# A decoder layer on eight cores: new instruction orders for five engines, and eight search steps per tile in place of ten

### What does this kernel compute?

```python
def swiglu(h, w1, w3, w2):
    return (jax.nn.silu(h @ w1) * (h @ w3)) @ w2

x = x + 0.5 * swiglu(rms_norm(x, g1), ffn1_w1, ffn1_w3, ffn1_w2)      # d_ff 2816, d_model 1024
z = rms_norm(x, gm) @ w_in
q, k, v, qi, ki, wi, u, g_attn, g_pool = split(z)
q, k, qi, ki = ...                                     # norms of q and k, rotary embedding of all four
# attention, 8 heads of 64, one shared k and v: each query keeps the 256 causal keys
# with the highest index score
score = einsum('bqhs,bqh->bqs', relu(einsum('bqhd,bsd->bqhs', qi, ki)), wi)
_, sel = top_k(where(causal, score, -inf), 256)
p = softmax(q . k[sel] / 8);  y_attn = p . v[sel]
y_pool = multiscale_pool(u, pool_w, pool_b, pool_scale)   # trailing means over 2, 4, 8, 16 tokens
x = x + (sigmoid(g_attn) * (y_attn @ proj_attn) + sigmoid(g_pool) * (y_pool @ proj_pool)) @ w_out
x = x + 0.5 * swiglu(rms_norm(x, g2), ffn2_w1, ffn2_w3, ffn2_w2)
```

### What was edited?

The search takes 8 steps in place of 10: steps 0, 1, 3, 4, 6, 7 on ScalarE and 2, 5 on VectorE are left. The strings for TensorE, ScalarE, VectorE and GpSimd are new and so are the PSUM banks (the string for SyncE is the same). `SILU` has 12 zeros in place of 71. With the Tanh form taken as needing no switch, the order of Silu and Exp calls on ScalarE changes function 53 times in place of 29. The long strings are cut here to their first lines.

```diff
--- before.py
+++ after.py
-NIT = 10
+NIT = 8
 TOPK = 256
...
-SILU = {n: s == "1" for n, s in enumerate("11001111100001111000011111111110011101110011110000011111111111111100011111111111011111111100000000001110110000011101111111111111111111001110000000000000000011000011110000010110")}
+SILU = {n: s == "1" for n, s in enumerate("11110111111111111111111111111111111111110011111111111111111111111100111111111111111111111111001110111010111111111111111111111111111111111111111111111110011111111111111111111111")}
 ORDER = {
     "pe": (
-        "ddeeeeeeeeeeeeeeeeeeeeeeeeeeeeeeeeeeeeeeeeeeeeeeeeeeeeeeeeeeeeeeeeeeeeeeeeeeeeeleeeeeeeeeeeeeeeeeeeeeeeeeeeddeeeeeeeeeeeeeeeeeeeeeeeeeeeeeeeeeeegegeee"
...
+        "ddeeeeeeeeeeeeeeeeeeeeeeeeeeeeeeeeeeeeeeeeeeeeeeeeeeeeeeeeeeeeeeeeeeeeeeeeeeeeeeeeeeeeeeeeeeeeeeeeeeeeeeeeeeeeeeeeeeeeeedeeeeeeedeeeeeeeeeeeegeelgeeee"
...
     "act": (
-        "dddddddddEEEEEEEEEEEEEEgEEEEddEddddddlEEEggdggggggEgEEggggEddddgdgdEEddaggjjjEjjjEgjjdEajjjahjEjjkElffEafaEfjjffEEhhEafafEEkElhEahbfEEfbbfffbfbffhlhbk"
...
+        "dddddddddEEEEEEEEEEEEEEEEddEddEdEEEEddgdgdggggggglEgEgggEgddEEdggdddagddjgjEjjEjgjjjEEjajajhEjjjElfEfadEfafjkfEjEfhfEhaaEEklhhEEabEfbEfbffbfhbffkblbhh"
...
     "dve": (
-        "ddddddddddddddddeeEeEegegggeggeggeggeggEeggEeggEeggEeggegfeeeEeEefEeEeeeedddddddddeeeeeegeggggggggegegegggeegagjdgjjejjjjeajffaehjjjjjjEeEeafkafkeejje"
...
+        "ddddddddddddddddeeeeggEegegggeeggggegeegeeeeeeggegeggggeggeededeededfddedededeggggfggegggeggggeegegajjgjgejdejajjjjfajejeefheajfjeafekekjfjjaefhheaffe"
...
     "pool": (
-        "eeeedeeeeeeeeeeeeeeeeeedddddddeeeegeegedeegeeeggggggegeegegeggeededdddddeadeaaeggeaaeaeeeaeaaeeaaeaeaaeebeebeeebeeebbbeeegggegggeggeeeggeeeeaaeaeeaaae"
...
+        "eeeedeeeeeeeeeeeeeedeededeeegdedededeeeegegegedgggeeggegggeeggeeddddedddeaaaedeegagaeeaeeaaeaeeaeaaaeeaebeebeeebeeebbbeeggegggggeegeegegeeeaeaaeeaaaee"
...
 BANKS = (
-    "012345670123456701234567012345670123456701234567102345671230456712034576123405734621057346273104526731045267104635257103271027465310473514260374263471"
...
+    "012345670123456701234567012345670123456701234567012345363701245671324051326470156430165423051754762305427340516723160457621345047051326740527135610456"
...
 )
```

More of the change, by code:

```diff
@@ L312 @@
 ORDER = {
     "pe": (
-        "ddeeeeeeeeeeeeeeeeeeeeeeeeeeeeeeeeeeeeeeeeeeeeeeeeeeeeeeeeeeeeeeeeeeeeeeeeeeeeeleeeeeeeeeeeeeeeeeeeeeeeeeeeddeeeeeeeeeeeeeeeeeeeeeeeeeeeeeeeeeeegegeee"
-        "eeeggeggeeeeeeeeeeggeeeaggjjjdeeeegejeeedeeajjahjeeeeeeekeeleeeeeaaeeeejeeeeeheeheeeeeaeaekeeeeeeekelheeeeeeaehbekeeeeeebbeeeeeeeeeeeebbeeeeeekeeheeee"
-        "lhebekhebeeeeeeeekeeebkeeheeeeeeehekeekgeegeeeeeeeeggggeeeeeeeeeeggeeeeeggaejjjejjeeeeggjeejeeaejaejeejgeejegjeeeeeaeejaeeeejeejeeejejeeeeeaaeeljgejee"
@@ L317 @@
[L317 to L324, removed]
@@ L325 @@
-        "ekeekhheeeekekhheeeekkcccciiiicciiiiiiiiiiiiddeeeeeeeeeeeeeeeeeeeeeeeeeeeeeeeeeeeeeeeeeeeeeeeeeeeeeeeeeeeeeeeeeeeeeeeeeeeeeeeeeeeeeeeeeeeeeeeeeeeeeeee"
+        "ddeeeeeeeeeeeeeeeeeeeeeeeeeeeeeeeeeeeeeeeeeeeeeeeeeeeeeeeeeeeeeeeeeeeeeeeeeeeeeeeeeeeeeeeeeeeeeeeeeeeeeeeeeeeeeeeeeeeeeedeeeeeeedeeeeeeeeeeeegeelgeeee"
+        "eeeegggegeeeeeeeeeggeeaggjjejeeeejeedegeeejeaaehjeeeeleeejeedeeeeaeeajhkeeeeeeeeeeeheeeeaeaekeeekeeeleheeeheeeabeeeekeebebheeeeeeeebeeeebeeeeeekeeeeke"
+        "ebeebleheeeeeeekeehhebeeekheeeeeeeeeekekgeegeeeeeeggggeeeeeeeeeggeeeeggjjajeeeeegejeeeejjegjejaaejeejeggeeeejejejeeeaeaejeeeejeejeeeeejeeeeajaeejleeee"
@@ new lines @@
+        "egeeeeeejaiejhiiiiiiiijhiikhjikiiikijhijheelikhiejeiiieeikjiiiiihiieeiijjeejiiiiekhjkehiejeikhkiihblkekehheeedbbeeeeeekheekebhbeeeeekkhdeheebbeekhekle"
+        "eekhheebeeeeeekheeeeekeheeekehegkehgeeekeheekegggghkeeeeekeeggeeaggeejjeeejegegeejedjeaeaejjeegjeeegjejeeeeejjejgdjeeeajaejjjeeeeeeeejeeeeejeeeejejaea"
+        "eeeejeeeeeejjjeeeeaiiielieliiijeiijjieieiihjeiiiehjiejieiijkiiihiekhjiiijjeikkjheeiijhkeehjeekejhiekjjkehelejekeleejheeeehjeeeeekjhekeeheeeekehjeeekkj"
+        "heeeieehekeheekhekiheeeeeelelekkeeiheeeeiheeieeeeeekheeiiieikeeeeheeeeekheeeeeeeeeeeeekekheebeekhheeeebekeebekeehheeekheeeebedkelebkeeeeeedeleeeehhebb"
@@ new lines @@
+        "eeeeekeeekheheeeeeeeeekebeekhheeeeeeeeekkhheeeeekeekehheeeeeeeeeekhkheegegekkeeeeggggeeeeeeeeeggaegejgejjejjeeeeggjaajeeeeejejejeeggjaajeejeejeejeeece"
+        "jjcaeeajceejeccejececejeccejecejjceceejjccacgejeijjeiejliljecejjijeehihiejijeieejjeeeeijeejieeiejeeeieejjeiekihjeeekeeejheeekjhikhjeekjheeekhjeeejjeke"
+        "jhkeehjeeekhjekehjeekhjelkjekejleiehjeeeeeheeekhjeekheeeeejkjhikhikhijkiihkihkhijkhikbkhhkhbblkklhdhdbkkhbhkeheekeekehheeeeeeebkkehbeeeeeeeeeeeeebkeee"
+        "eeeeeehheceeekcehekeceeeeeeekecehheeeeeekchceeeeceekeeeheekeckeceeeeeelelceehheeeekcchekheeecekkhheeeeeecekkehheeckkceehheeececekekeeehheeeekeekhheeec"
@@ L326 @@
+        "keceekhheeeekkeeeeeeeeeeciiicicciiiiiiiiiiiiddeeeeeeeeeeeeeeeeeeeeeeeeeeeeeeeeeeeeeeeeeeeeeeeeeeeeeeeeeeeeeeeeeeeeeeeeeeeeeeeeeeeeeeeeeeeeeeeeeeeeeeee"
         "eeeeeeeeeeeeeeeeeeeeeeeeeeeeeeee"
@@ L328 @@
     "act": (
-        "dddddddddEEEEEEEEEEEEEEgEEEEddEddddddlEEEggdggggggEgEEggggEddddgdgdEEddaggjjjEjjjEgjjdEajjjahjEjjkElffEafaEfjjffEEhhEafafEEkElhEahbfEEfbbfffbfbffhlhbk"
-        "bhbggghgggghgkEgEEggggEEEggEggajjjjEjjjjjjgjjgEjjaEjjajjjjEggfEjjfajjjjaffEjEjjffjjjEffaajjElgEjjfjEEjfaEjijfijjfjjihihfifihjjfjfjiihihjjlhEijjffEiifi"
-        "khijjfiijjjffdjjjfddhdjjhfdjjhhddldbhkfbfbhffbbhhffhhbffbhdlhhkbgggggghhgEghhEgEhgggghEkEdddgdgdddEaEggdjjjjEjgjjjjjgEjajajjjEjjgjjjjjgEjjjjEjjagjjadE"
@@ L332 @@
[L332 to L335, removed]
@@ L336 @@
-        "EEE"
+        "dddddddddEEEEEEEEEEEEEEEEddEddEdEEEEddgdgdggggggglEgEgggEgddEEdggdddagddjgjEjjEjgjjjEEjajajhEjjjElfEfadEfafjkfEjEfhfEhaaEEklhhEEabEfbEfbffbfhbffkblbhh"
+        "bggghgghgggEkgEggEggEggEEgjjjgajEjjgEjjjjjjgjjajaEjjEgjgEjjfjEjfjjEjaajffEjjjffEjEfjjajjajEjlEjfEjgfjjaEjifijfihifhijjihfjfijijhjjihjlhEjjiffEiifkijfj"
+        "ihifijjfjjdjdjdhfjhjjjddhdhddlbhkfbfbhfhfhbbffhfdhbbhlhbgkhgggghgghEghEhgEhgggghEkdddgdEgdagdEgddjjjEjggjjjEjjajaEjjjjgjEgjEjjjjEjjjjjgjajjjEjajjjdfjE"
@@ new lines @@
+        "jfjEjEjjfjjjfjaEaEjfjjEfEjjfEjajijlilfijfEjijjfijjifjjhijfjjifjhiijfjjiihjjihijjjjjhjijhjjhjhjijjjjhjljkjjlhjfjhfjhjjfhfhjjjhffhjhfhhEElklEEdhEhdfEfhd"
+        "EffdEEdhfEhEdfdEfEhEbdhEhEbbhhEhEbkblEElEEdhhbbhhbggghhhhghghggghhEgkggEggEEggagjjgEjjjEjgjjjjjjaagjjEjjEjgjjajjajjjEgjEjjjcjjEjjjjajjEcaffjjcEjfjjfEc"
+        "jcjjfjcjjjfjjfacjEjjjcEgjijjjjjlljjijEjjjjjhhifjjjjifjjEjEjfjjijfjjjEiEfjEjjjifhjjfhjjjhjhijjhjjjhjjjjjjhhjjjhjjhjjhjjljjjkljfhjjhfhjjhfjjfjhjhfhjjfhd"
+        "ddhhdfhjdbdhhdhjbdblklhhdhbbhhEEhhEfEbbfEhEbfEEfEhhEcfEfchEEhfhEcEhEhEcEkcEEllhEhchhEhhchhchchchhhchhhckccccdddddddddEEEEEEEEEEEEEEEEEEEEEE"
@@ L337 @@
     ),
     "dve": (
-        "ddddddddddddddddeeEeEegegggeggeggeggeggEeggEeggEeggEeggegfeeeEeEefEeEeeeedddddddddeeeeeegeggggggggegegegggeegagjdgjjejjjjeajffaehjjjjjjEeEeafkafkeejje"
-        "hahfEeefaefffefkahkfEhEeebeeddfdddddebfdefeffffbehhkkhebeehehgkeggggggggeEekgEgggeEeEggEegajjjjegjjjejjjjagegjjjjajjeffejjjgagjjejfjajjfjjjeefeajfjjff"
-        "fafjfjeejjejafejjjiijjjjifiehhifihfjjjfiijhffhjijffiejhjfiiikjhijefiikjjjifjiijihjjejfhifffhihiijjffbhekfhkbedfhhebfhhefffhfdddddbhhekkedddhheEeghhEgg"
@@ L342 @@
[L342 to L345, removed]
@@ L346 @@
-        "bffhhfdbkhhdkddddhdddbhhefehhEeEefbeefEhefcfEeeEehhEeffEehcEeEehhEceEehhEeEkeEekEecEeEhhehchcehhcehhecehhehehhhehhekkiiiiiiiiiiiiiiiidddddddddEeEeeeEe"
-        "EeEeEeeeeeEeEeEeEeEeeEeeeEeeeeeeeee"
+        "ddddddddddddddddeeeeggEegegggeeggggegeegeeeeeeggegeggggeggeededeededfddedededeggggfggegggeggggeegegajjgjgejdejajjjjfajejeefheajfjeafekekjfjjaefhheaffe"
+        "kkaEheeffEbeeefdbedfdddehehdfdbdfeffkhekbehehehgkggggggggegegggekeggeejjjgjagjejjejjjjagjjjjagjejfefejajgjjjfjejjagjfjeejjfejafjfjffjajefjeejajejjfiji"
@@ new lines @@
+        "ifhijjihjhijfejfijifhfjjhjiffeijjjfiihikifehjiijkjjjiijijifjhfhjjjifihifjihffebhkdfkhebfehhfhbefhffhedbhddddehkdeddkehhghEehgggggggEgeehghgggkggeeaggj"
+        "kjjejjejagjejjgjajejdjjejjjgejjgjjjjajjfjjjjejafjjjejjejfejjjajejjfjaeejejfjafjfjffifijejjijefijejjjjdiijfdijdjhjijdjhfiijfjidjiefjfihhjjjjijjhfidjjhf"
+        "ehjjhjdjjjjjhjejkjhjkejjehfjjhhjdehfhjejiehfhfjfefjhheeifiehifkEkieEfeehifieheiiEhefeehffeEhhbeeEhehhbefedhekkebeehhebehdedhdhddedhddehhehehehhggggggg"
+        "ggkgeegggkeeggajjgegjjjjjajjjjjagejjgeejajjjjjjajjjjejejajjjjcjjffjejegjafjgjjjjcefccjejjjcacjjfjjjfjfjjjjfjjiecejjjjjjjjiffjijcjjjiejjfjhejejjjjijfjj"
@@ L348 @@
+        "eiejjjeihfjjjhjefjhjjhjfjhejfjhjjhjejjjfjhjjhjjhjefjhjhjjjjejikjkjhhjefejjehjjhjfhhjjjhiiiiihjfihihfijhfhbhfhjfdkbhhdddkhdddddhheebfhhefehbeeeeehfehce"
+        "hecfehffehhfecehkkeceeEchhEeecehhhhchehcehhhehhehehehkkeeiiiiiiiiiiiiiiiidddddddddeeeeeeeeeeeeeeeeeeeeeeeeeeeeee"
     ),
     "pool": (
```

(22 more changed lines are left out.)

### What did one profiled run look like?

How to read it: one execution, slowest core, us unless ns; L and a number is a source line. 1 busy time by engine, 2 the same in 40 slices (tenths; PEclk the granted TensorE clock), 3 DMA queues, 4 the chain that set the end, 5 groups by cost and what they waited for, 6 DMA issues and landing times.

```text
span 1633.8 us, 25415 instructions; the slowest of 8 cores (1622.3 to 1633.8 us)
## 1 busy us (share of the span) xinstructions
PE 1488.3 (91%) x7088; PEld 645.1 (39%) x7088; DVE 1073.1 (66%) x1652; ACT 860.5 (53%) x1547; POOL 544.9 (33%) x689
## 2 busy tenths in 40 slices
PE   4988889999999999799999999888997799996999
PEld 2433443443333444343344444333332344443444
DVE  3522589668878788889886545988897756333331
ACT  2220266545687746577877523568988673331110
POOL 1133355445524455433113242542211421115110
PEclk9998899999999999899999999999998899998999
DMA  6999868896788586669699689376766187894797
GB/s 123 153 178 187 176 109 134 144 192 115 126 131 134 107 152 135 103 110 148 129 189 152 108 159 164 71 130 109 127 126 147 31 139 130 150 177 108 118 154 153
DMA packets 63062, 221.65 MB, mean 136 GB/s; under 512 B 7120, under 2 KB 7376, under 8 KB 62928
## 3 DMA queue, kind: packets, MB, share of 16 engines
q0 software_dynamic: 53424, 186.34, 70.3%
q1 hardware_dynamic: 9504, 33.70, 6.0%
HBM read 389.55 MB, written 16.78 MB: 249 GB/s over the span
## 4 chain that ended last, share of the span: by engine, by line
PE 65%; DVE 11%; issue 8%; ACT 7%; DMA 5%; POOL 3%; DVEq 0%; ACTq 0%; SPq 0%; POOLq 0%
PE pp L638 14%; PE pp L622 13%; PE pp L610 13%; PE pp L784 5%; PE pp L819 3%; DVE sc L1243 3%; PE pp L771 3%; PE pp L806 3%; PE pp L691 3%; DMA fw<-ffn_down 3%; ACT maskb L953 2%; PE pp L759 2%; DMA xs<-x 2%; ACT R L944 2%; PE pp L718 1%
## 5 line engine op out<-in xcount | busy, mean ns | idle before, releaser
L610 PE MATMUL pp<-hT,fw 128*128 128x512 bf16 x1408 | 350.5, 387 | 18.5 <-DVE hT L1089 9.1
L622 PE MATMUL pp<-hT,fw 128*128 128x512 bf16 x1408 | 345.7, 384 | 1.6 <-DVE gT L1105 1.1
L638 PE MATMUL pp<-gT,fw 128*128 128x512 bf16 x1408 | 331.1, 385 | 11.6 <-DMA fw<-ffn_down 9.3
L1404 POOL DMA_DIRECT2D fw<-ffn_up x176 | 97.1, 552 | 439.5 <-PE pp L622 344.3
L1243 DVE SCALAR_TENSOR_TENSOR sc<-R,wsgn,sc 128x512 f32<-128x512 f32 (+3 forms) x266 | 226.4, 870 | 13.9 <-ACT R L944 5.0
L944 ACT ACTIVATE R<-pp,wabs 128x512 f32<-128x512 f32 (+3 forms) x304 | 180.0, 635 | 60.2 <-DVE sc L1243 44.9
L610 PEld LDWEIGHTS pp<-hT,fw 128*128 128x128 bf16 x1408 | 135.1, 99 | 190.7 <-issue 44.1
L638 PEld LDWEIGHTS pp<-gT,fw 128*128 128x128 bf16 x1408 | 133.5, 99 | 188.0 <-issue 43.5
L622 PEld LDWEIGHTS pp<-hT,fw 128*128 128x128 bf16 x1408 | 135.2, 99 | 171.6 <-issue 23.3
L953 ACT ACTIVATE maskb<-sc,sm 128x384 bf16<-128x384 f32 (+13 forms) x98 | 128.3, 1309 | 24.7 <-DVE sm L1288 16.8
L1340 DVE TENSOR_TENSOR E<-E,mT 128x1024 bf16<-128x1024 bf16 x136 | 102.3, 762 | 51.7 <-ACT E L977 51.5
(11 more groups left out here) (196 smaller groups left out, 2102.9 us busy)
## 6 DMA issues: line engine op xcount, KB each, us to landing
fw<-ffn_up POOLq DMA_DIRECT2D x176, 512.0 KB, 6.9
fw<-ffn_down POOLq DMA_DIRECT2D x88, 512.0 KB, 7.4
mw<-mix_w POOLq DMA_DIRECT2D x46, 512.0 KB, 8.7
mw<-mix_w POOLq DMA_DIRECT2D x56, 384.0 KB, 6.4
xs<-x SPq DMA_DIRECT2D x32, 512.0 KB, 10.0
x<-xs SPq DMA_DIRECT2D x16, 512.0 KB, 9.2
out<-xs SPq DMA_DIRECT2D x16, 512.0 KB, 6.6
mw<-mix_w POOLq DMA_DIRECT2D x4, 400.0 KB, 7.8
```

Source lines behind the costliest of these rows:

```text
L610: mm = e.matmul(bank(b), lhsT=wv[:, c, :], rhs=hT[:, c, :], start=c == 0, stop=c == 7)
L622: mm = e.matmul(bank(b), lhsT=wv[:, c, :], rhs=hT[:, c, :], start=c == 0, stop=c == 7)
L638: mm = e.matmul(bank(b), lhsT=fslot[i % FW_SLOTS][:, q % 16 * 128:q % 16 * 128 + 128], rhs=gT[:, f, :], start=f == 0, stop=f == 21)
L1404: e.dma_start(out=fslot[i % FW_SLOTS], in_=up_d[k][:, 2048 * j:2048 * j + 2048]).then_inc(d_fw[i % FW_SLOTS], 16)
```

### How long did it take before?

| | |
|---|---|
| time, median of 3 (lowest to highest) | 1640.18 us (1635.13 to 1641.73) |
| the profiled execution's own time | 1635.35 us |
| its span on the slowest core | 1633.8 us |
| spans of the 8 cores | 1622.3 to 1633.8 us |
| mean granted TensorE clock, by core | 0.968 to 0.975 |
| PE busy / DVE busy / ACT busy / POOL busy | 1488.3 / 1073.1 / 860.5 / 544.9 us |
| the chain that ended last | PE 65%, DVE 11%, issue 8%, ACT 7%, DMA 5%, POOL 3% |

### What was predicted before the run?

The prediction took TensorE to bound the kernel, busy 1488.3 of 1634 us. Of 120 us of idle time in the middle about a fifth, 22 us, would go: 1640 - 22 = 1618 us, range 1592 to 1646 us.

### Did it help?

The edit saved 3.5% of the run time.

The changed kernel takes 1582.88 us (1579.73 to 1583.81) against 1640.95 us (1635.13 to 1641.73) before, a ratio of 0.9651 with a 95% interval of 0.9613 to 0.9689. The two medians are over four executions each; one of the four, in which a die ran at a lower clock, is left out of the ranges and the ratio, and without it the medians are 1581.96 and 1640.18 us.

A forecast was written before the change was run, and what follows sets the result against it.

The forecast's parts named there:

- TensorE bounds the kernel, only its idle time and its clock can be won.: Whole kernel: TensorE busy 1488.3 of 1634 us, work untouched; only 145.5 us idle and time lost to lower clock winnable.
- Of the 120 us of idle time in the middle a fifth, 22 us, will go.: TensorE's idle time between start and end: about a fifth of 120 us expected to go, 1640 - 22 = 1618 us.
- VectorE falls to about 1003 us.: VectorE's busy time: from 1073 to about 1003 us, through near 30 us of search work and 40 us of Silu operations.
- It pays where TensorE waits for VectorE or the search.: Removed work, none on TensorE's queue, pays only at such waits or where the new order has filler work at hand.
- ScalarE wins 30 us and loses them to 24 more table loads.: ScalarE's busy time: 30 us won, 31 us lost to about 24 loads of 1.28 us, staying near 860 us.
- The way to a slower end, exposed table loads.: Loads before Silu or Exp hold PSUM banks; half of 24 exposed is 15 us, hence 1655 us; slower chance 0.14.

### Why was the prediction right or wrong?

**The main cause.** The gain of 58 us comes from the new orders of the engines and their PSUM banks, given the lighter work. With the removed work taken out of the old orders (eight steps, Silu form in 61 more tiles) the kernel took 1643.9 us; the same work in the new orders takes 1582.9 us, 61 us less. The orders in turn need the shorter search: with ten steps in them the kernel took 1627.2 us. Of these 44 us, some 14.5 belong to the later slots that the end of the search had there (eight steps in those slots took 1597.4 us). The 29.8 us left are the two steps themselves. TensorE's wait for the search's mask was 0.3 us, 11.6 us with the later slots and 15.0 us with ten steps, so it explains most of the price of the slots and little of the price of the steps. With the two steps TensorE's idle time rose from 122.5 us (eight steps in the later slots) to 143.5 us, spread over many waits. Which of the four new orders, or the banks, brings the 61 us was not measured, as they were only changed together.

**"TensorE bounds the kernel, only its idle time and its clock can be won."** Right, and both were won: idle time fell by 29.9 us, busy time by 21.6 us, of which about 15 us, an estimate, go with the granted clock, 0.968 to 0.978 on the profiled core.

**"Of the 120 us of idle time in the middle a fifth, 22 us, will go."** This is the step that failed. The fraction was a guess, and it stood for the whole sum. The profiled span fell by 51.5 us. Idle time is 29.9 us of that, 8 us more than the guess. The other 21.6 us are shorter busy time, for which the sum had no term at all, although the prediction had named the clock as time to be won: the stretch from 1200 to 1300 us, at 0.88 before, ran at 0.95 after and issued 417 matmuls in place of 363. The guess also had no term for what the new orders put side by side, as it went through the operations that disappear, and those, taken out of the old orders, gained nothing (1643.9 us).

**"VectorE falls to about 1003 us."** The removed work was sized nearly right: taken out of the old orders it left VectorE at 1007.1 us. In the new orders it fell to 981.5 us. The weighted sums of the index scores account for this: 226.4 us before and 194.2 us after for the same 266 operations, 32.2 us, more than the 21.5 us that the forecast lacked, as other groups rose (the first product of the index scores from 506 to 607 ns). In the old order sums stood beside GpSimd's rotation of q, and two of them took 4.47 us there. With the rotation cut to one head of eight, the old orders gained 30.7 us and the new ones 10.1 us, so about 20 of the 61 us, with some 10 us of doubt, are what the rotation cost the old order more than the new one. One way to TensorE shows in the trace: in the old orders ScalarE's relu waited 44.0 us for the sums, 21.9 us with the cut, and while it waits it holds a PSUM bank. Of TensorE's 12.2 us of waiting at the transposes of q there, 4.4 us were put down to such a relu and 7.8 us to the rotated q itself; with the cut 0.3 us were left, and 0.2 us in the changed kernel. The cut shortens the chain of q too, and the runs do not part the two in the time.

**"It pays where TensorE waits for VectorE or the search."** Half right. In the old orders the search was hardly waited for (2.8 us for the mask over the span), and eight steps alone changed nothing: 1638.6 us. As far as it was tested, VectorE's load was not it either. With 61 silu multiplications done twice in the new orders, VectorE's busy time rose by 33 of the 91.6 us that it had lost, and the kernel took 1587.3 us, 4 us more and within the uncertainty. What these runs point to is which result comes late for TensorE's next matmul in a fixed queue.

**"ScalarE wins 30 us and loses them to 24 more table loads."** Right: 53 loads in place of 29, each 1283 ns, and 857.8 us busy in place of 860.5. Eight steps alone took 27.9 us from ScalarE. The Trainium skill, "ScalarE: Activation LUTs", section "What ACT_TABLE_LOAD costs", gives about 1283 ns for the load as well, and the trace agrees. That section of the Trainium skill adds about 1380 ns of drain to every switch. The trace has no such gap: in the kernel before, an exponential ended at 257.24 us, the load ran from 257.25 to 258.53 us, and the next activation began at 258.55 us.

**The way to a slower end, exposed table loads.** The new orders were not slower; what their 24 more loads cost was not measured alone. In the old ones with eight steps, 28 more loads together with less work for VectorE took 1643.9 us against 1638.6 us, 5 us in that direction.

**What stays open.** About 40 of the 61 us are not assigned to one cause. They show in the trace as shorter waits in many places (the index-score matmuls' wait for a bank that ScalarE's relu still reads, 8.3 to 1.0 us; the wait for the masked exponentials, 13.8 to 6.8 us) and as clock; the wait for the feed-forward weights rose against them, from 4.5 to 13.4 us. GpSimd's old order in the changed kernel was not tried, nor were orders laid out afresh for ten steps, which could do better than 1627 us.

### What carries over to other kernels?

Where every engine's queue is fixed and one engine is nearly full, work that this engine does not wait for can be removed without winning anything: here two search steps and 61 silu operations gained nothing in the old orders, while a shorter rotation, which did hold others up, gained 31 us in the same orders. So take the work out of the old order first and measure. Then count what a new layout can win from two pools, the idle time and the time lost to a lower clock; in the kernel before, the window without a gap had a clock of 1.00 and the one that was busy 81.4 of 100 us had 0.88. When laying out, look for operations whose mean differs from their median (870 and 746 ns here, the longest 3471 ns) and at what runs beside the long ones.

### What did the runs show of the hardware?

VectorE's score sums, which read two tensors from SBUF, were held up while GpSimd's `tensor_tensor` on SBUF ran: two took 4.47 us (3.33 and 1.02 us), against a median of 0.746 us for one. GpSimd lost time too: the last two operations of that rotation took 1.00 and 1.17 us there, 0.73 and 0.72 us in the changed kernel. The reciprocal, with one input, ran its 3.34 us beside the same GpSimd operations unslowed. The mean of the 266 sums was 870 ns in the old order, 757 ns there with a short rotation, 744 ns in the new order and 710 ns with both. The Trainium skill, "SBUF — State Buffer", section "Who interferes with whom", states this rule: a VectorE instruction with two SBUF inputs contends with a GpSimd instruction that reads SBUF, one with at most one SBUF input outside the two-port modes does not. The trace agrees in both halves, with the 4.47 us and the 3.34 us.

A search of six steps in the new orders took as long as one of eight, 1578.1 against 1582.9 us with overlapping intervals, while ten cost 29.8 us more than eight in the same, later slots. The price of a serial chain beside a nearly full engine was not even over these steps; whether the bend belongs to the steps or to the later slots is open, as six steps were not run in the later slots nor ten in the earlier ones.
